# The first block's rotary exchange of halves: copies from GpSimd's queue in place of products with a constant matrix

**Trace summary.** One profiled execution on the slowest core, in us unless ns is written; L12 is line 12 of the kernel. 1 busy time (PEld: TensorE's weight loads), 2 busy tenths in 40 slices (PEclk: granted clock), 3 DMA queues, 4 the chain that ended last, 5 costly groups with the idle time before them and its releaser, 6 DMA issues.

```text
span 1486.6 us, 25861 instructions
## 1 busy us (share of the span) xinstructions
PE 1438.4 (97%) x9976; PEld 1283.5 (86%) x9976; DVE 957.2 (64%) x1516; ACT 721.2 (49%) x1252; POOL 95.7 (6%) x153
## 2 busy tenths in 40 slices
PE   6999999989999998999999999999999999999997
PEld 6999989769999998877778788888889887889997
DVE  5888779677666678865654447654246745646665
ACT  5444465366444466346445353222245446555444
POOL 4700000000000000102001000000000102010000
PEclk9999999999999999999999999999999999999999
DMA  7766645526766744642321224543333542335663
GB/s 279 248 212 202 220 132 197 172 70 232 227 214 221 229 154 152 190 153 78 86 83 60 71 72 156 170 127 114 101 112 100 156 124 83 100 93 184 206 211 130
DMA packets 72440, 227.43 MB, mean 153 GB/s; under 512 B 7072, under 2 KB 21408, under 8 KB 71840
## 3 DMA queue, kind: packets, MB, share of 16 engines
q1 hardware_dynamic: 54528, 194.67, 40.5%
q10 hardware_dynamic: 16416, 27.34, 5.7%
q0 software_dynamic: 1408, 4.20, 1.2%
HBM read 220.94 MB, written 1.05 MB: 149 GB/s over the span
## 4 chain that ended last, share of the span: by engine, by line
PE 83%; DVE 6%; DMA 5%; ACT 4%; issue 2%; SPq 0%; DVEq 0%; ACTq 0%
PE ps L558 33%; PE ps L571 21%; PE ps L563 17%; DMA ring<-stream 4%; DVE w_lo L478 2%; ACT w_hi L1329 2%; PE ps L586 2%; PE ps L1079 1%; PE ps L1095 1%; PE ps L1087 1%; PE ps L1163 1%; PE ps L1152 1%; PE ps L1132 0%; DMA pk<-pack 0%; PE ps L1112 0%
## 5 line engine op out<-in xcount | busy, mean ns | idle before, releaser
L478 DVE TENSOR_TENSOR w_lo<-ring,w_hi 128x1024 fp32r<-128x1024 f32 (+1 forms) x347 | 414.6, 1201 | 267.0 <-ACT w_hi L1329 262.6
L1329 ACT ACTIVATE w_hi<-ring 128x1024 fp32r<-128x1024 f32 (+1 forms) x347 | 360.5, 1040 | 325.1 <-DMA ring<-stream 245.9
L558 PE MATMUL ps<-hn_hi,w_hi 128*128 128x256 f32 (+1 forms) x1720 | 489.3, 315 | 3.6 <-ACT w_hi L1329 1.7
L558 PE MATMUL ps<-hn_lo,w_hi 128*128 128x256 f32 (+1 forms) x1720 | 480.4, 309 | 0.0
L558 PEld LDWEIGHTS ps<-hn_hi,w_hi 128*128 128x128 f32 x1720 | 323.5, 188 | 26.9 <-issue 5.3
L558 PEld LDWEIGHTS ps<-hn_lo,w_hi 128*128 128x128 f32 x1720 | 323.5, 188 | 19.4 <-issue 0.7
L563 PE MATMUL ps<-hn_hi,w_lo 128*128 128x256 f32 (+1 forms) x1720 | 288.5, 310 | 0.5 <-DVE w_lo L478 0.5
L563 PEld LDWEIGHTS ps<-hn_hi,w_lo 128*128 128x128 f32 x1720 | 244.7, 188 | 20.1 <-DVE w_lo L478 0.7
L1398 ACT ACTIVATE area<-ps 128x512 f32<-128x512 f32 (+1 forms) x136 | 67.1, 507 | 192.0 <-PE ps L563 177.9
L571 PE MATMUL ps<-area_r,w_hi 128*128 128x256 f32 (+1 forms) x578 | 132.3, 323 | 1.2 <-ACT area L1398 0.7
L571 PEld LDWEIGHTS ps<-area_r,w_hi 128*128 128x128 f32 x578 | 96.3, 189 | 10.8 <-DVE w_lo L478 0.9
(11 more groups left out here) (331 smaller groups left out, 1845.5 us busy)
## 6 DMA issues: line engine op xcount, KB each, us to landing
ring<-stream SPq DMA_DIRECT2D x359, 512.0 KB, 3.8
mod_at<-mod_stream ACTq DMA_DIRECT2D x24, 512.0 KB, 5.5
area<-mod_stream ACTq DMA_DIRECT2D x22, 512.0 KB, 4.7
area<-area POOLq DMA_DIRECT2D x16, 128.0 KB, 5.2
area<-area POOLq DMA_DIRECT2D x8, 256.0 KB, 4.0
pk<-pack ACTq DMA_DIRECT2D x1, 1610.0 KB, 7.3
pk<-pack SPq DMA_DIRECT2D x1, 1549.0 KB, 12.0
h<-x_in SPq DMA_DIRECT2D x1, 1024.0 KB, 4.8
```

The lines of the kernel that those rows point to most:

```text
L478: eng.tensor_tensor(lo[:, 0:w], raw, hi[:, 0:w].bitcast(F32), ALU.subtract).then_inc(lo_ready[who], 1)
L558: m = pe.matmul(dst, weights[0][wcols], x[n][xcols], start=(start and n == 0), stop=False, skip_group_check=True)
L1329: act.activation(w_parts(name)[0][:, 0:w], ring[:, u % RING, PLACE:PLACE + w], ACT.Copy).then_inc(hi_ready, 1)
```

**Old kernel.**

| | before |
|---|---|
| time, median of 3 runs | 1483.34 us (1478.86 to 1489.10) |
| profiled execution, own time | 1488.34 us |
| its span | 1486.6 us |
| PE busy | 1438.4 us (97%) |
| DVE busy | 957.2 us (64%) |
| ACT busy | 721.2 us (49%) |
| POOL busy | 95.7 us (6%) |
| chain that ended last | PE 83%, DVE 6%, DMA 5%, ACT 4%, issue 2% |
| granted TensorE clock | 0.996 |

**Computes.**

```python
def rope(x, pos):
    half = HEAD_DIM // 2                      # 32
    inv = ROPE_THETA ** (-jnp.arange(half, dtype=jnp.float32) / half)
    ang = pos[:, None] * inv[None, :]
    cos = jnp.cos(ang)[None, :, None, :]
    sin = jnp.sin(ang)[None, :, None, :]
    x1, x2 = xf[..., :half], xf[..., half:]
    return jnp.concatenate([x1 * cos - x2 * sin, x1 * sin + x2 * cos], axis=-1)

def first_block(...):
    h = h + 0.5 * swiglu(rmsnorm(h), ...)
    z = rmsnorm(h) @ w_in
    q, kc, vc, ksl, vsl, kw, vw, g, u = jnp.split(z, split_at, axis=-1)
    q, kc, ksl, kw = rope(q), rope(kc), rope(ksl), rope(kw)
    o_nsa = nsa_attention(q, kc, vc, ksl, vsl, kw, vw, gates, ...)
    o_s5 = s5_mixer(u, ...)
    h = h + jnp.concatenate([o_nsa, o_s5], axis=-1) @ w_out
    ...
```

**Patch.** The products with the constant matrix go, and with them their four uses of PSUM banks. GpSimd's instruction stream gets, before what it did next, four rounds: it waits until the step's last tile has been evicted and until the previous rotation is done, and issues four SBUF-to-SBUF copies of 32 partitions, which write the exchanged halves into scratch. VectorE multiplies the scratch in place with a sine table that carries the sign. Both constant matrices (`rot64`, in the first constant load; `rot128`, unused, in a later one) are dropped, so the tile `pk` is 250 columns narrower.

`swaps("d")` gives the four copies: partitions 0-31 from 32-63, 32-63 from 0-31, 64-95 from 96-127, 96-127 from 64-95.

```diff
--- before.py
+++ after.py
@@ -125,7 +125,7 @@
 
 PACK = [
     ("g_ffn1", 8), ("g_mix", 8), ("g_ffn2", 8), ("g_ple", 8), ("g_final", 8), ("g_pre", 16), ("g_post", 16),
-    ("b_mod", 48), ("ident", 128), ("ones", 128), ("rot64", 128), ("steps", 256), ("pT", 512),
+    ("b_mod", 48), ("ident", 128), ("ones", 128), ("steps", 256), ("pT", 512),
 ]
 PACK1 = [
     ("a_re", 16), ("a_im", 16), ("log_dt", 16), ("s5_d", 4), ("b_glu", 4), ("b_re", 512),
@@ -133,7 +133,7 @@
     ("cos1", 256), ("sin1", 256), ("causal", 128), ("cmask", 32), ("cneg", 32), ("gmask", 2),
 ]
 PACK2 = [
-    ("lamq", 256), ("lamk", 256), ("ret_logit", 16), ("wsT", 1024), ("rot128", 128),
+    ("lamq", 256), ("lamk", 256), ("ret_logit", 16), ("wsT", 1024),
     ("cosr", 256), ("sinr", 256), ("cosd", 256), ("sind", 256), ("dist", 512), ("jrow", 4),
 ]
 width = lambda parts: sum(n for _, n in parts)
@@ -146,9 +146,9 @@
 
 BANK_USES = (
     [(("lags",), "act")] + [(("u", j), "act") for j in range(4)] + [(("kc",), "act"), (("vc",), "act")]
-    + [(("q", 0), "act"), (("rot", 0), "dve"), (("q", 1), "act"), (("q", 2), "act"), (("rot", 1), "dve"), (("q", 3), "act")]
-    + [(("ks",), "act"), (("s5y", 0), "dve"), (("kw",), "act"), (("rot", 2), "dve")]
-    + [(("vg", 0), "act"), (("vg", 1), "act"), (("rot", 3), "dve"), (("s5y", 1), "dve")]
+    + [(("q", 0), "act"), (("q", 1), "act"), (("q", 2), "act"), (("q", 3), "act")]
+    + [(("ks",), "act"), (("s5y", 0), "dve"), (("kw",), "act")]
+    + [(("vg", 0), "act"), (("vg", 1), "act"), (("s5y", 1), "dve")]
     + [(("cmpk",), "act"), (("cmpv",), "act"), (("s5y", 2), "dve"), (("s5y", 3), "dve")]
     + [(("glu", 0), "act"), (("turn",), "act"), (("glu", 1), "act"), (("kcmp",), "act"), (("vcmp",), "dve")]
     + [(("glu", 2), "act"), (("cscore",), "dve"), (("glu", 3), "act"), (None, None), (("cprob",), "act")]
@@ -189,6 +189,7 @@
 RET_AT = [0, len(RET[0]), len(RET[0]) + len(RET[1])]
 VN_AT = [0, 4, 6]
 RING_ROPED = {("rk", 0): 1, ("rq", 0): 2, ("rk", 1): 3}
+TURNED = [(("kc",), (6, 7)), (("q", 1), (0, 2)), (("q", 3), (2, 4)), (("kw",), (4, 6))]
 SWAPS = {"d": P // (HD // 2), "r": P // HD}
 SWAPPED = {}
 for _flag, _groups in enumerate(((("dk", 0), ("dq", 1)), (("dq", 0), ("rq", 1)), (("rk", 0), ("rq", 0), ("dk", 1), ("rk", 1)))):
@@ -372,6 +373,11 @@
             at = 2 + 2 * EARLY_ROPES[l].index(part)
             return aux[:, at:at + 2, :].rearrange("p a b -> p (a b)").rearrange("p (a b) -> p a b", b=T)
 
+        def early_swapped1(n):
+
+            a, b = TURNED[n][1]
+            return sq[:, 6 + n % 2, 0:T * (b - a)].rearrange("p (a b) -> p a b", b=T)
+
         def swaps(part):
 
             half = HD // 2 if part[0] == "d" else HD
@@ -736,18 +742,6 @@
                                       skip_group_check=True)
                 m.then_inc(s("s5_y"), 1)
 
-            rotations = [[6], [0, 1], [2, 3], [4, 5]]
-            turned_tiles = [("kc",), ("q", 1), ("q", 3), ("kw",)]
-
-            def rotate(n):
-
-                bank_free(pe, ("rot", n))
-                wait_taken(pe, turned_tiles[n])
-                for h_, z in enumerate(rotations[n]):
-                    m = pe.matmul(bank(BANK["rot", n][0], T * h_, T), c("rot64"), zq[:, z, :], start=(h_ == 0), stop=True,
-                                  skip_group_check=True)
-                m.then_inc(s("rotated"), 1)
-
             def project_gates(cc_):
 
                 wt = split_unit(("vg", cc_))
@@ -775,18 +769,14 @@
             project(("vc",))
             s5_in(0)
             project(("q", 0))
-            rotate(0)
             project(("q", 1))
             project(("q", 2))
-            rotate(1)
             project(("q", 3))
             project(("ks",))
             s5_out(0)
             s5_in(1)
             project(("kw",))
-            rotate(2)
             project_gates(0)
-            rotate(3)
             project_gates(1)
             s5_out(1)
             s5_in(2)
@@ -2120,18 +2110,13 @@
 
             def rope(n):
 
-                a, b = ((6, 7), (0, 2), (2, 4), (4, 6))[n]
-                w = b - a
+                a, b = TURNED[n][1]
                 z = zq[:, a:b, :]
-                tmp = sq[:, 6 + n % 2, 0:T * w].rearrange("p (a b) -> p a b", b=T)
-                rot = bank(BANK["rot", n][0], 0, T * w).rearrange("p (a b) -> p a b", b=T)
-                tab = lambda name: c(name).unsqueeze(1).broadcast_to([P, w, T])
-                if n > 1:
-                    dve.wait_ge(s("roped"), n - 1)
-                dve.wait_ge(s("rotated"), n + 1)
-                tt_(tmp, rot, tab("sin1"), ALU.mult).then_inc(dve_evac, 1)
+                tab = lambda name: c(name).unsqueeze(1).broadcast_to([P, b - a, T])
+                dve.wait_ge(s("rotated"), 64 * (n + 1))
+                tt_(early_swapped1(n), early_swapped1(n), tab("sin1"), ALU.mult)
                 link(tt_(z, z, tab("cos1"), ALU.mult))
-                tt_(z, z, tmp, ALU.add).then_inc(s("roped"), 1)
+                tt_(z, z, early_swapped1(n), ALU.add).then_inc(s("roped"), 1)
 
             def states_in(j):
 
@@ -2786,6 +2771,12 @@
                         pool.tensor_tensor(aux[:, 2 + n % 2, v], retz[:, 4 + hh, 0:T], aux[:, 4 + k % 2, v], ALU.mult)\
                             .then_inc(s("q_decayed"), 1)
 
+            for n, (tile, (a, b)) in enumerate(TURNED):
+                wait_taken(pool, tile)
+                if n >= 1:
+                    pool.wait_ge(s("roped"), n)
+                for to, of, rows in swaps("d"):
+                    pool.dma_start(early_swapped1(n)[to:to + rows, :, :], zq[of:of + rows, a:b, :]).then_inc(s("rotated"), 16)
             pool.wait_ge(s("s5_y"), 4)
             wait_taken(pool, ("s5y", 3))
             pool.tensor_copy(late_cond(1), cond_silu(1)).then_inc(s("pool_laid"), 1)
@@ -2904,21 +2895,16 @@
     f32 = np.float32
     t = np.arange(T, dtype=f32)
     v = {"ident": np.eye(P, dtype=f32), "ones": np.ones((P, P), f32)}
-    for name, head in (("rot64", 64), ("rot128", 128)):
-
-        m = np.zeros((P, P), f32)
-        for d in range(P):
-            first = d % head < head // 2
-            m[d + head // 2 if first else d - head // 2, d] = -1.0 if first else 1.0
-        v[name] = m
+    turned = lambda head: np.where(np.arange(P) % head < head // 2, -1.0, 1.0).astype(f32)[:, None]
     inv = (10000.0 ** (-np.arange(32, dtype=f32) / f32(32))).astype(f32)
     v["cos1"], v["sin1"] = rope_table(64, [t], [inv])
+    v["sin1"] = v["sin1"] * turned(64)
     row, colp = np.repeat(np.arange(T // 64, dtype=f32), 64), np.tile(np.arange(64, dtype=f32), T // 64)
     for name, head in (("r", 128), ("d", 64)):
         nf = head // 4
         inv = (10000.0 ** (-np.arange(nf, dtype=f32) / f32(nf))).astype(f32)
         v["cos" + name], v["sin" + name] = rope_table(head, [row, colp], [inv, inv])
-        v["sin" + name] = v["sin" + name] * np.where(np.arange(P) % head < head // 2, -1.0, 1.0).astype(f32)[:, None]
+        v["sin" + name] = v["sin" + name] * turned(head)
     p = np.arange(P)
     v["causal"] = np.where(p[None, :] <= p[:, None], 0.0, NEG).astype(f32)
     q = p[:, None, None] + P * np.arange(2)[None, :, None]
```

**Predicted.** The prediction took VectorE, with hardly any slack between 236 and 266 us, to tie TensorE and set the end. Stalls of 4.2 us less 1.9 us saved, less some 0.2 us for a shorter load, gave 1485 us, range 1478 to 1492.

**Outcome.** Run time stayed within half a per cent, up by 0.44%.

| | before | after |
|---|---|---|
| time, median | 1482.62 us (10 runs) | 1490.27 us (10 runs, 1488.69 to 1493.47) |
| ratio to before, 95% interval | | 1.0044 (1.0027 to 1.0061) |
| profiled execution, own time | 1488.34 us | 1493.47 us |
| its span | 1486.6 us | 1491.7 us |
| PE busy | 1438.4 us | 1442.7 us |

The ratio is an estimate over all runs of both kernels; it is not the quotient of the two medians (1.0052). The profiled execution after the change is the slowest of its ten.

What follows compares the result with a forecast made beforehand.

Steps and rivals of the forecast that it cites:

- The upper end, 1492 us: Strongest way to a slower end: a round trip of 9.6 us at each exchange, making the stalls 10.4 us.
- the sum: First block: VectorE stalls of 4.2 us less 1.9 us off the end, about 2 us slower.
- TensorE loses 3.0 us of work: First block's projections, 236 to 266 us: fourteen products leave TensorE's chain, about 3.0 us; at most about 1.9 come off the end.
- A round trip of 6.5 us: Each exchange after the first takes about 6.5 us; VectorE stalls about 2.0 us before rotation 1, 2.2 before rotation 3.
- These waits pass on to the end: VectorE's stalls at rotations 1 and 3 pass to the next state-space step, the scores and the end: 4.2 us.
- Moving the tiles has no price: Dropping the matrices moves all tiles behind them in SBUF; no row prices that, so the range carries it.
- the 0.2 us: First constant load, shorter by a tenth: some 0.2 us taken off the forecast.

**Why the prediction was right in its range and wrong in its sum.**

The forecast was 1485 us, between 1478 and 1492: about 2 us slower, the rest of 4.2 us that VectorE waits for copies less 1.9 us that TensorE saves. Measured were 1490.27 against 1482.62 us, ratio 1.0044 (1.0027 to 1.0061).

The main cause of the measured loss is TensorE's clock. After the change TensorE stands still for 3.08 us ahead of the second `s5_out`, where it waits for VectorE's `states_back(1)`; the granted clock falls from 1.00 (2.4 GHz) to 0.50 (1.2 GHz) and stays there for some 20 us, and the work between that step and the bulk of the third `s5_out`, 10.3 us before (262.27 to 272.52), takes 18.6 us (258.87 to 277.46). The stage, measured from GpSimd's clearing of the block to a small VectorE step of the compressed attention, which no edit touches, took 73.95 us before and 82.72 us after the change. With seven products that nobody reads put into the pause, and nothing else touched, VectorE waited for its copies as before, but TensorE didn't pause, the clock stayed at 1.00, the stage took 74.37 us and the kernel 1484.37 us (ratio 1.0007, 0.9991 to 1.0024).

The Trainium skill, page "TensorE: Matmul & The Clock Gate", section "The HAM clock gate", names the two levels; windows of this trace that lie wholly in one level show just these, 1.00 and 0.50.

That the time lies in the range is luck. The upper end, 1492 us, was there for round trips of 9.6 us at each exchange; they took 5.8 and 5.1 us from the first issue to the first use, and 6.3 and 5.6 us from the end of the rotation before, shorter than the 6.5 us of the sum. What filled the range was the clock, which the prediction doesn't name. The direction, slower, is no proof of the sum either: with the pause filled the kernel is as fast as before within the interval.

Point by point:

- TensorE loses 3.0 us of work, of which at most 1.9 us can come off the end, since VectorE ties it. Right in size. With the copies issued early enough that VectorE never waited for them, the stage was 1.3 us shorter than before and the kernel took 1482.58 us (ratio 0.9981, 0.9964 to 0.9998); with the exchange left out altogether the stage was 2.5 us shorter (71.42 us) and the kernel took 1483.40 us (ratio 0.9994, 0.9980 to 1.0008).
- A round trip of 6.5 us, so that VectorE waits 2.0 us at rotation 1 and 2.2 us at rotation 3, not at 0 and 2. Right in place; the waits were 2.07 and 1.25 us. The prediction gave as a reason that all exchanges share the scratch; but the scratch is used in turns, and an exchange needs only the rotation two steps back to be done. The copies land in 1.8 us at best and 3.5 in the middle, 3.7 to 4.3 in the second exchange and 2.4 to 3.6 in the fourth. The Trainium skill, page "DMA: Bandwidth & Descriptors", section on the anatomy of a DMA on the gpsimd path, gives a fit of about 2.0 us and the bytes at 436 GB/s, an estimate of 2.15 us for 64 KB; this trace has its fastest copy near it and its median above it.
- These waits pass on to the end, 4.2 us in the sum. The term was too large: with TensorE kept busy in its pause, waits of 2.09 and 0.92 us made the stage 1.7 us longer than with the copies issued early, and 3.0 us longer than with the exchange left out. These are single executions, and the term is known no better than that. Part of the wait at rotation 1 took the place of the 1.31 us in which VectorE had waited for TensorE before the change.
- The sum, about 2 us slower. This is the step that failed: it added times of instructions at the speed that they had before, and took TensorE's wait for VectorE as something that is over when VectorE is done. The two terms that it had, 3 us of TensorE's work gone and VectorE 2 us late, both widen the same gap: counted from the start of the stage TensorE came 2.8 us earlier to `s5_out` (33.5 us behind it, 36.3 before the change) and its input 0.9 us later (36.4 us, 35.5 before), where 0.8 us of slack had been. The idle time itself costs little beyond the terms of the sum: with the pause filled the stage was 0.4 us longer than before (74.37 against 73.95). The clock behind the pause cost another 8.3 us, and together that is the 8.8 us of the stage.
- Moving the tiles has no price, and the range carries it. It cost nothing that shows: with the tiles back in their places the kernel took 1492.04 us beside 1491.62 us of the change on the same chip. Nor does the 0.2 us show that the prediction took off for a shorter first constant load: it landed 5.9 us after its issue in both profiled executions.

The loss of TensorE's products doesn't make the fall alone: with the products gone and no copy to wait for, TensorE's pause was 1.04 us and the clock stayed at 1.00. Late copies with the products still in place were not run; that they would be harmless is argued from the filled pause, not shown.

**What to carry to other kernels.**

Before work is taken off an engine that is busy throughout, look for the next point where it waits for another engine: the work may be what fills that wait. When the change also delays that other engine, add both shifts at the same wait, and if the result is a pause of some microseconds on TensorE, price what comes behind it at the lower clock as well (here pauses of 2.02 to 3.08 us ahead of `s5_out` were followed by it, one of 1.04 us was not). Copies that replace products should be issued when their data are there, without a wait for an earlier user of scratch that they don't share: here that alone turned 0.4% slower into 0.2% faster.

**What the runs showed of the hardware.**

- After the change the clock stayed at 0.50 from about 258.3 to 278.8 us although the windows show TensorE busy for all 5.00 us of each stretch from 260 us on; the work there was small products (of 64 and 63 columns), gates and the compression's products.
- The fall can come after the pause has ended: in an execution of the change with all tiles in their old places TensorE took up its work again at 259.89 us, after a pause of 2.02 us, and the clock fell at about 261.2 us.
- The length of a pause doesn't decide alone. Ahead of the mixer's norm TensorE paused 2.43 us before the change and 2.37 us after it. In the kernel before, the clock fell behind it; in the kernel after, it didn't. In the execution named above it fell at the same place behind a pause of 2.34 us, which is shorter than 2.37. Windows of 2.5 us, before and after:

```profile
205.00:207.50 2.50, 2.50 (x7) 1.97 (x7) 1.89 (x2) 1.35 (x5) 0.00 (x0) 0.50 0.05 20
```

```profile
205.00:207.50 2.50, 2.50 (x71) 1.97 (x70) 0.64 (x2) 1.01 (x3) 0.00 (x0) 1.00 0.03 7
```

- Four issues from GpSimd took 1.96 us, 0.49 us each, so that a third or more of the round trip of 5.1 to 5.8 us had passed when the last copy was issued.
